# Another order of the conditioning groups, and units of x between their parts

### What is the reference?

```python
sc = jax.nn.silu(c)
mod = (jnp.einsum('bd,de->be', sc, w_ada[l]) + b_ada[l])[:, None, :]
sh_m, sc_m, gt_m, sh_f, sc_f, gt_f = jnp.split(mod, 6, axis=-1)
h = rms_norm(x, g_mix[l]) * (1 + sc_m) + sh_m
u = jnp.einsum('btd,de->bte', h, w_in[l]) + b_in[l]
...
x = x + gt_m * mix
h2 = rms_norm(x, g_ffn[l]) * (1 + sc_f) + sh_f
ff = jnp.square(jax.nn.relu(jnp.einsum('btd,df->btf', h2, w_up[l])))
x = x + gt_f * jnp.einsum('btf,fd->btd', ff, w_down[l])
```

### What was edited?

The groups are loaded in the order 0, 2, 1, 3: place `g` holds the columns of group `ADA_ORDER[g]`, and `group_out` writes the rows of `mod` that belong to it. So the two plain groups now give the first half of the shift and the first half of the scale, and after them half of the scales (depths 0 to 511) is computed, with a semaphore of its own. x's tiles are issued as (0, 1), (2, 3), none, (4 to 8) behind the four places instead of (0), (1, 2), (3), (4 to 8). Units 0 to 3 are transposed ahead of the split groups' parts on TensorE, and on ScalarE and VectorE they stand between the parts of the third and of the fourth place. The other half of the scales comes after the fourth place, then units 4 to 15. The normalizations of the late tiles move within the queues. The buffer of the four groups becomes four buffers with gaps of 256 elements.

```diff
@@ -70,6 +70,7 @@
 ADA0 = 4
 ADA_PLAIN = 2
+ADA_ORDER = (0, 2, 1, 3)
 LATE = ADA_G - ADA0 - ADA_S
 ROW_L = 4 * (ADA0 + ADA_S)
@@ -151,10 +152,12 @@
                     [("x2", [P, NT, D], F32)])
         conv_a, smp_prod, gel, x2 = rx["conv_a"], rx["smp_prod"], rx["gel"], rx["x2"]
-        rh = shared([("ada0", [P, ADA0, KD, GW], F32)],
+        rh = shared([("ada0_0", [P, KD, GW], F32), ("ada_pad0", [P, GW // 2], F32), ("ada0_2", [P, KD, GW], F32),
+                     ("ada_pad1", [P, GW // 2], F32), ("ada0_1", [P, KD, GW], F32), ("ada_pad2", [P, GW // 2], F32),
+                     ("ada0_3", [P, KD, GW], F32)],
                     [("tmp_a", [P, KD, TOK], F32), ("tmp_b", [P, KD, TOK], F32)],
                     [("act_hi", [P, KD, TOK], F32R), ("act_lo", [P, KD, TOK], F32R)])
-        ada0, act_hi, act_lo = rh["ada0"], rh["act_hi"], rh["act_lo"]
+        ada0, act_hi, act_lo = [rh[f"ada0_{i}"] for i in range(ADA0)], rh["act_hi"], rh["act_lo"]
         tmp_a, tmp_b = rh["tmp_a"], rh["tmp_b"]
         rw = shared([("ld_sa", [120, 2, WA], F32), ("ld_c", [9, 2, D], F32),
@@ -222,7 +225,7 @@
         xt_done, mf_a, mf_d, mh_a, mh_d = (sem(n) for n in ("xt_done", "mf_a", "mf_d", "mh_a", "mh_d"))
         nhi_done, nlo_done = sem("nhi_done"), sem("nlo_done")
         nlo_even, nlo_odd = sem("nlo_even"), sem("nlo_odd")
-        sc_done = sem("sc_done")
+        sc_done, sc_half = sem("sc_done"), sem("sc_half")
         hi_ready, lo_ready = sem("hi_ready"), sem("lo_ready")
         strip_a, strip_b = sem("strip_a"), sem("strip_b")
         evac_a, evac_b = sem("evac_a"), sem("evac_b")
@@ -341,12 +344,13 @@
             sp.wait_ge(c_in, 32)
             for g in range(ADA0):
                 for h in range(2):
-                    sp.dma_start(ada0[:, g, 4 * h:4 * h + 4, :],
-                                 wada_v[:, 4 * h:4 * h + 4, g * GW:(g + 1) * GW]).then_inc(ada0_in[g][h], 16)
+                    at = ADA_ORDER[g] * GW
+                    sp.dma_start(ada0[g][:, 4 * h:4 * h + 4, :],
+                                 wada_v[:, 4 * h:4 * h + 4, at:at + GW]).then_inc(ada0_in[g][h], 16)
                 if g == ADA0 - 1:
                     for s in range(2):
                         load_piece(0, s, win_v[:, :, s * WA:s * WA + P], True)
-                for t in ((0,), (1, 2), (3,), (4, 5, 6, 7, 8))[g]:
+                for t in ((0, 1), (2, 3), (), (4, 5, 6, 7, 8))[g]:
                     load_x(t)
             sp.wait_ge(nlo_even, KD + 1)
             sp.wait_ge(nlo_odd, KD)
@@ -742,9 +746,10 @@
             def group_out(g, bank, col):
                 act.wait_ge(ada_tr, g + 1)
+                row = 4 * (ADA_ORDER[g] if g < ADA0 else g)
                 for i in range(4):
-                    last = act.activation(mod[:, bass.ds(4 * g + i, 1), :], ps[:, bank, col + 9 * i:col + 9 * i + 9].unsqueeze(1),
-                                          ACT.Identity, bias=par[:, bass.ds(C_BADA + i + 4 * g, 1)])
+                    last = act.activation(mod[:, bass.ds(row + i, 1), :], ps[:, bank, col + 9 * i:col + 9 * i + 9].unsqueeze(1),
+                                          ACT.Identity, bias=par[:, bass.ds(C_BADA + i + row, 1)])
                 last.then_inc(ada_evac, 1)
             def ada_split(m, i):
@@ -765,7 +770,7 @@
                 g, i = ADA_PLAIN + e // 4, e % 4
                 act.wait_ge(ada0_in[g][i // 2], 16)
                 wait(act, ada0_free, e - 3)
-                act.activation(ada_h[:, e % 4, :], ada0[:, g, 2 * i:2 * i + 2, :].rearrange("p a b -> p (a b)"),
+                act.activation(ada_h[:, e % 4, :], ada0[g][:, 2 * i:2 * i + 2, :].rearrange("p a b -> p (a b)"),
                                ACT.Copy).then_inc(ada0_hi, 1)
             def norm_x(t):
@@ -784,49 +789,55 @@
             act.activation(sp[:, 3, :], sp[:, 2, :], ACT.Ln).then_inc(k_done, 1)
             norm_x(1)
             rows9(0)
+            group_out(0, 0, P)
+            norm_x(2)
+            rows9(1)
+            group_out(1, 0, P + 36)
+            norm_x(3)
+            def unit_full(u):
+                k, cols, bank = unit(u)
+                act.wait_ge(xt_done, u + 1)
+                wait(act, nlo_even, u // 2 - 1)
+                act.activation(xu[:, u % 4, :], ps[:, bank, :], ACT.Identity, scale=sc_m[:, k, 0:1],
+                               bias=mod[:, M_SHM + k, 0:1]).then_inc(mf_a, 1)
+            def unit_high(u):
+                k, cols, _ = unit(u)
+                act.wait_ge(mf_d, u // 2 + 1)
+                act.activation(act_hi[:, k, cols], xu[:, u % 4, :], ACT.Copy).then_inc(mh_a, 1)
             for e in range(4):
                 ada0_high(e)
-            group_out(0, 0, P)
-            norm_x(2)
-            norm_x(3)
-            rows9(1)
+            act.wait_ge(sc_half, 1)
+            unit_full(0)
+            unit_full(2)
+            unit_high(1)
+            unit_high(3)
             for e in range(4, 8):
                 ada0_high(e)
-            group_out(1, 0, P + 36)
             act.wait_ge(ada0_free, 4)
             group_rows(2, 6)
             strip_hi(0, 0, strip_a, 0)
             strip_hi(1, 1, strip_b, 0)
             group_out(2, 0, P + 72)
+            norm_x(4)
             act.wait_ge(ada0_free, 8)
             group_rows(3, 7)
-            norm_x(4)
             group_out(3, 0, P + 108)
             norm_x(5)
             act.wait_ge(sc_done, 1)
...
-            unit_full(0)
-            for p in range(KD):
+            unit_full(4)
+            for p in range(2, KD):
                 if p < KD - 1:
                     unit_full(2 * p + 2)
                 unit_high(2 * p + 1)
-                if p < 2:
-                    norm_x(6 + p)
-                if p == 4:
+                if p == 2:
+                    norm_x(6)
+                    norm_x(7)
+                if p == 5:
                     norm_x(8)
             act.wait_ge(mf_d, KD + 1)
             act.activation(act_hi[:, :, SEQ:TOK], xs, ACT.Copy).then_inc(mh_a, 1)
@@ -1198,11 +1209,11 @@
             dve.wait_ge(c_silu, 1)
             dve.tensor_tensor(stk[:, :, C_LO:C_LO + 9], c_t[:, :, :],
                               stk[:, :, 0:9].bitcast(F32), ALU.subtract).then_inc(c_cp, 1)
-            def scales(dst, row0, col):
-                g = par[:, col:col + KD].unsqueeze(2).broadcast_to([P, KD, 9])
-                dve.scalar_tensor_tensor(out=dst[:, :, :], in0=mod[:, row0:row0 + KD, :], scalar=1.0,
-                                         in1=g, op0=ALU.add, op1=ALU.mult).then_inc(sc_done, 1)
+            def scales(dst, row0, col, k0, k1, done):
+                g = par[:, col + k0:col + k1].unsqueeze(2).broadcast_to([P, k1 - k0, 9])
+                dve.scalar_tensor_tensor(out=dst[:, k0:k1, :], in0=mod[:, row0 + k0:row0 + k1, :], scalar=1.0,
+                                         in1=g, op0=ALU.add, op1=ALU.mult).then_inc(done, 1)
             def scale_rows(n, t, src, dst):
@@ -1268,21 +1279,17 @@
             dve.tensor_scalar(k4[:, 1, :], ln_, -4.0, None, ALU.mult).then_inc(k_done, 2)
             dve.tensor_scalar(hb[:, 0, :], par[:, C_BGA:C_BGA + J], 0.5, None, ALU.mult).then_inc(k_done, 2)
             dve.tensor_scalar(hb[:, 1, :], par[:, C_BGX:C_BGX + J], 0.5, None, ALU.mult).then_inc(k_done, 2)
-            for e in range(4):
-                ada0_low(e)
             for h in range(2):
                 dve.wait_ge(sa_tr, h + 1)
                 dve.tensor_copy(ga_s[:, :, 4 * h:4 * h + 4, 0:KA - 1],
                                 ps[:, 2 + h, 0:480].rearrange("p (j b s) -> p j b s", j=J, s=KA - 1)).then_inc(sa_cp, 1)
             scale_x(2)
+            dve.wait_ge(ada_evac, 2)
+            scales(sc_m, M_SCM, C_GMIX, 0, KD // 2, sc_half)
             scale_x(3)
-            for e in range(4, 8):
-                dve.wait_ge(ada0_free, e - 3)
+            for e in range(4):
                 ada0_low(e)
-            scale_x(4)
-            dve.wait_ge(ada_evac, ADA0)
-            scales(sc_m, M_SCM, C_GMIX)
-            dve.wait_ge(sc_done, 1)
+            dve.wait_ge(sc_half, 1)
             def unit_full(u):
@@ -1292,19 +1299,42 @@
                 dve.tensor_scalar(xu[:, u % 4, :], ps[:, bank, :], sc_m[:, k, 0:1], mod[:, M_SHM + k, 0:1],
                                   ALU.mult, ALU.add).then_inc(mf_d, 1)
-            scale_x(5)
-            unit_full(1)
-            for p in range(KD):
+            def unit_low(p):
+                k, cols, _ = unit(2 * p)
+                dve.wait_ge(mh_d, p + 1)
+                dve.tensor_tensor(act_lo[:, k, cols], xu[:, 2 * p % 4, :], act_hi[:, k, cols].bitcast(F32),
+                                  ALU.subtract).then_inc(nlo_even, 1)
+            def unit_high(p):
                 k, cols, _ = unit(2 * p)
                 dve.wait_ge(mf_a, p + 1)
                 dve.tensor_copy(act_hi[:, k, cols], xu[:, 2 * p % 4, :]).then_inc(mh_d, 1)
-                if p in (1, 2):
-                    scale_x(5 + p)
```

(80 more changed lines are left out.)

### Where does the old version spend its time?

One profiled execution on the slowest core, in us unless ns is written; L12 is line 12 of the kernel. 1 busy time (PEld: TensorE's weight loads), 2 busy tenths in 40 slices (PEclk: granted clock), 3 DMA queues, 4 the chain that ended last, 5 costly groups with the idle time before them and its releaser, 6 DMA issues.

```text
span 1215.2 us, 16606 instructions
## 1 busy us (share of the span) xinstructions
PE 1167.9 (96%) x6099; PEld 1043.9 (86%) x6099; DVE 959.7 (79%) x1087; ACT 415.9 (34%) x707; POOL 537.2 (44%) x331
## 2 busy tenths in 40 slices
PE   6699999999899999999999999999999999999995
PEld 2588999988698889899898898898898898898894
DVE  1759999996896656768778878878878778778778
ACT  4842344323872434132231231231231231231226
POOL 0227778532521101747633534534534534534525
PEclk9798999999969999999999999999999999999998
DMA  9523343321515101121021121121120120120113
GB/s 297 194 70 103 109 120 104 109 66 52 167 62 182 35 1 35 35 66 39 1 71 35 35 69 34 35 69 32 37 69 28 41 69 25 44 69 20 49 52 147
DMA packets 80813, 87.39 MB, mean 72 GB/s; under 512 B 3816, under 2 KB 61440, under 8 KB 80771
## 3 DMA queue, kind: packets, MB, share of 16 engines
q1 hardware_dynamic: 78949, 85.82, 23.0%
q10 hardware_dynamic: 1822, 1.00, 0.3%
HBM read 81.72 MB, written 5.08 MB: 71 GB/s over the span
## 4 chain that ended last, share of the span: by engine, by line
PE 69%; DVE 13%; issue 12%; ACT 3%; DMA 2%; DVEq 1%; SPq 1%; ACTq 0%
PE ps L1918 12%; PE ps L1915 12%; PE ps L1916 12%; PE ps L2018 6%; PE ps L2020 6%; PE ps L2019 6%; PE ps L1759 3%; PE ps L1761 3%; PE ps L1760 3%; DVE ps L1361 2%; DMA ada<-in_w_ada 2%; DVE ps L1509 2%; DVE ps L1514 1%; DVE x L1518 1%; DVE ps L1513 1%
## 5 line engine op out<-in xcount | busy, mean ns | idle before, releaser
L625 POOL TENSOR_TENSOR w_lo<-raw,w_hi 128x1024 fp32r<-128x1024 f32 (+1 forms) x52 | 99.6, 1927 | 264.5 <-ACT w_hi L1119 178.4
L1509 DVE TENSOR_TENSOR ps<-ps,gt_p 128x1024 f32<-128x1024 f32 x136 | 167.6, 1232 | 46.1 <-PE ps L1918 46.0
L1915 PE MATMUL ps<-wd_hi,ff_hi 128*128 128x512 f32 x512 | 199.4, 389 | 0.0
L1916 PE MATMUL ps<-wd_lo,ff_hi 128*128 128x512 f32 x512 | 199.4, 389 | 0.0
L1759 PE MATMUL ps<-act_hi,w_hi 128*128 128x384 f32 (+1 forms) x528 | 176.3, 334 | 5.5 <-POOL w_lo L467 4.6
L1760 PE MATMUL ps<-act_lo,w_hi 128*128 128x384 f32 (+1 forms) x528 | 173.3, 328 | 0.0
L1761 PE MATMUL ps<-act_hi,w_lo 128*128 128x384 f32 (+1 forms) x528 | 173.3, 328 | 0.0
L1511 DVE TENSOR_TENSOR x<-x,ps 128x1024 f32<-128x1024 f32 x136 | 166.1, 1221 | 4.7
L1918 PE MATMUL ps<-wd_hi,ff_lo 128*128 128x512 f32 x512 | 157.8, 389 | 0.0
L1361 DVE SCALAR_TENSOR_TENSOR ps<-ga,caw,ps 128x1024 f32<-128x1024 f32 x112 | 134.2, 1283 | 0.0
L467 POOL TENSOR_TENSOR w_lo<-raw,w_hi 128x1024 fp32r<-128x1024 f32 x22 | 53.3, 2435 | 176.5 <-ACT w_hi L733 98.4
(11 more groups left out here) (300 smaller groups left out, 2367.1 us busy)
## 6 DMA issues: line engine op xcount, KB each, us to landing
raw<-in_w_up SPq DMA_DIRECT2D x32, 512.0 KB, 4.3
raw<-in_w_down SPq DMA_DIRECT2D x32, 512.0 KB, 3.4
raw_ada<-in_w_ada SPq DMA_DIRECT2D x24, 512.0 KB, 3.8
ada<-in_w_ada SPq DMA_DIRECT2D x8, 1024.0 KB, 14.9
x<-in_x_prompt SPq DMA_DIRECT2D x16, 512.0 KB, 8.3
raw<-in_w_in SPq DMA_DIRECT2D x16, 512.0 KB, 5.3
raw<-in_w_out SPq DMA_DIRECT2D x8, 512.0 KB, 3.4
ada_late<-in_w_ada SPq DMA_DIRECT2D x8, 512.0 KB, 4.9
```

What stands on the lines that cost most here:

```text
L625: pool.tensor_tensor(dst, src, high.bitcast(F32), ALU.subtract).then_inc(sum_lo, 1)
L1509: dve.tensor_tensor(src, src, gt_p[:, :], ALU.mult).then_inc(gated, 1)
L1915: mm(out, ah, wh, start=(k == 0), stop=False)
L1916: mm(out, ah, wl, start=False, stop=False)
```

### How fast was the old version?

| | before |
|---|---|
| time, median of 3 runs (lowest to highest) | 1220.25 us (1219.41 to 1220.95) |
| the profiled execution's own time | 1217.03 us |
| its span in the profile | 1215.2 us |
| PE busy | 1167.9 us (96%) |
| DVE busy | 959.7 us (79%) |
| ACT busy | 415.9 us (34%) |
| POOL busy | 537.2 us (44%) |
| mean granted TensorE clock | 0.979 |
| HBM read, written | 81.72 MB, 5.08 MB |

### What happened to the run time?

New time over old: 1.0031, so close to no change.

| | before | after |
|---|---|---|
| time, median (lowest to highest) | 1220.1 us (1217.57 to 1222.34), 9 runs | 1223.41 us (1221.39 to 1226.43), 9 runs |
| ratio to before, 95% interval | | 1.0031 (1.0020 to 1.0041) |
| the profiled execution's own time | 1217.03 us | 1224.79 us |
| its span | 1215.2 us | 1223.0 us |
| PE, DVE, ACT, POOL busy | 1167.9, 959.7, 415.9, 537.2 us | 1170.4, 958.7, 415.6, 539.2 us |

The kernel became slower by 0.31%, 2.4 to 5.0 us by the interval. Busy time hardly moved; the time is lost in waits.

A forecast was written before the change was run, and what follows sets the result against it. The prediction took handoffs between ScalarE, VectorE and TensorE to bound the stretch before the first projections, with delays carrying through almost whole. 7.1 us lost and 4.4 gained gave +2.7, so 1222.9 us, range 1218 to 1227.

The forecast's parts named there:

- the sum: Ahead of the first projections: 7.1 us lost before the second scales, 4.4 gained after them, +2.7 us in all.
- The first products are gated by the stage before them, and a delay there carries through: Before the first projections no engine is at its peak; a delay from TensorE's product start at 63.29 us carries through almost whole.
- Two pairs of units fewer after the scales shorten that stretch from 14.4 to 10 us, a gain of 4.4: Scales to first product: two pairs remain of four, with two normalizations and 4.24 us of transposes; 10 us, gain 4.4.
- The scales come at 56 us, 7 later: Second scales, after the last low part and tile 5's scaling: at about 56 us, 7 later than before.
- the forecast 49.5: End of VectorE's last low part: eight low parts take 9.3 us, two pairs between them some 4.5; near 49.5 us.
- the first low part: VectorE's first low part, behind tiles 2 and 3 and two group outputs: at 35.5 us instead of 29.5.
- the two pairs between the parts: Two pairs of units between the low parts, full, high and low parts with POOL contention: some 4.5 us added.
- The mis-sized term: Last low part to second scales: product, row copy, transposes, group output, normalization and scaling of tile 5, 5.5 to 7 us.
- The waits for transfers are filled, but ScalarE now waits for TensorE's small transposes: ScalarE ahead of the first split part: transfer waits of 1.72 and 0.89 us filled, waits for small transposes added, unpriced.

### Why was the prediction right, and where a step of it failed?

The prediction was 1222.9 us (1218 to 1227), slower, against 1223.41 us measured, a ratio of 1.0031 (1.0020 to 1.0041). Its path was right: the loss arises ahead of the first products and carries through. That the number came so near is in part luck: the sum put the first product 2.7 us later, in the trace it came 4.72 us later, and 3.3 us of that show in the medians.

The main cause of the loss: the change makes ScalarE copy out the rows of a group and, soon behind in its queue, write the output of the same group, which first needs TensorE's transposes of these rows. ScalarE stood idle there four times, 2.63, 1.14, 1.88 and 1.15 us, and everything behind in its queue came later by it; the 2.6 us of waits for transfers that the change filled are less than that. For the first two groups, the plain ones, the experiment shows it. The normalizations of tiles 2 and 3, which stand in the same queue anyway, were put into these two gaps (with tile 3's scaling ahead of the first half of the scales on VectorE, which was not run by itself). The two waits fell from 3.77 to 1.05 us, the parts behind them started 2.7 us earlier, and the time went back to before: ratio 1.0000 (0.9991 to 1.0009). In its trace the first product came 3.39 us earlier, at 64.62 us; more than 2.7 us because TensorE made the fourth place's products at 2.4 GHz in that execution and at 1.2 GHz in that of the changed kernel (0.39 and 0.63 us each), which took 1.35 us off the third wait. The same swap at the last two groups gave nothing more that could be measured (0.9996, 0.9986 to 1.0005, first product at 65.14 us): there ScalarE then waited for the second scales instead.

Point by point:

- *The first products are gated by the stage before them, and a delay there carries through.* Right. The first product came 4.72 us later and VectorE's convolution 4.84 us later, and the median grew by 3.3 us (2.4 to 5.0).
- *Two pairs of units fewer after the scales shorten that stretch from 14.4 to 10 us, a gain of 4.4.* The size was right (9.91 us), the reason only in part. With all four pairs put behind the second scales and all else as changed, the stretch was 12.9 us; so the two pairs are worth 3.0 us, and the scales then came 3.3 us earlier. At the first product moving the units had next to no net effect (0.33 us). That run took 1.0052 (1.0038 to 1.0066) of the time of before, and 1.0035 (1.0025 to 1.0046) with the units' transposes moved back too; neither can be told with certainty from the changed kernel's 1.0031, and neither is better.
- *The scales come at 56 us, 7 later.* They came at 58.10, 9.26 later. The last low part ended at 48.98 us, near the forecast 49.5, because two errors cancelled: the first low part came at 36.23 instead of 35.5 us, and the two pairs between the parts took 3.5 instead of 4.5 us. The mis-sized term is what follows it, forecast at 5.5 to 7 us and measured at 9.12. The queue at the end has tile 4 ahead of the last row copy, tile 5 ahead of the scales, and the two waits of 1.88 and 1.15 us; with the fourth place's products at 2.4 GHz (in the run with the first two waits filled) it was 7.98 us. But with the old order at that end the scales came 2.43 us earlier and the first product only 0.91, so this error costs less than it looks.
- *What the sum missed.* It was made up at the second scales, and it took the split of the fourth pair of units for what starts the products. In every trace the first product starts 4.6 to 5.7 us after VectorE begins to scale tile 7 (57.57 to 63.29 us before, 63.25 to 68.01 after): TensorE's queue has the transposes of units 8 to 13, which hold tile 7, ahead of the first products, and VectorE's queue has tile 7's scaling ahead of that split (which ended at 67.76 us after, so there the two end together). Tile 7 is normalized on ScalarE; up to there ScalarE's work grew by 1.2 us and its idle time by 5.1.
- *The waits for transfers are filled, but ScalarE now waits for TensorE's small transposes.* The prediction named this without a price, and put the delay of the first low part down to it and to the tiles and outputs that stand ahead of the parts. That work alone was not the cost: it is in the queue in any order, and with the third place's parts put back ahead of the outputs and tiles, the units wholly back and x issued as before, the time stayed at 1.0034 (1.0022 to 1.0046). There ScalarE again waited 2.60 us for transfers, and 4.46 us ahead of three of the four outputs.
- *The transfers.* The load order alone, in the old queues, made ScalarE wait 3.98 us instead of 2.61 for the third place, and the first product came 1.8 us later in its trace; its median did not differ measurably (1.0006, 0.9996 to 1.0016). In the changed kernel the parts come after their data has landed, and issuing x's tiles as before moved the first product by 0.01 us.

Left open: each start is read from one execution, and the median differences do not follow them to the microsecond (with the first two waits filled the first product is still 1.33 us later than before, and the time is the same). Part of this is the clock, which differs between executions of one kernel. Sorted afterwards by mean granted clock, the kernel with the load order alone took 1217.96 to 1218.98 us in its six executions at 0.979, the kernel before beside it 1217.26 to 1217.42 us in five, so its later start may cost a microsecond that the medians hide. The return of the time holds at equal clock: with the first two waits filled, the four executions at 0.976 took 1219.72 to 1219.80 us, the eleven of the kernel before beside them 1219.25 to 1220.61 us.

### What carries over to other kernels?

Where one engine hands a small result to another and needs the answer back, put work that is due anyway between the two instructions in its queue; a reorder that makes them neighbours turns the round trip into idle time. Before pricing a move, find the instruction that the next stage waits for last in every trace (here tile 7's scaling, not the scales), and count work and idle time on the queue that leads up to it. A filled gap pays only where the engine does not wait for the next result instead: filling the first two brought the work behind them 2.7 us forward and the time back to before, filling the last two nothing that could be measured.

### What did the runs show of the hardware?

With x's tiles issued as in the kernel before and all else as changed, the second plain product ended 0.8 us earlier, and yet nothing came earlier: in the stretch from 31.20 to 33.10 us TensorE's granted clock was 0.50 (1.2 GHz) in that run and 1.00 (2.4 GHz) in the changed kernel, after the same 2.68 us of idle time, and the eight small transposes took 1.87 us instead of 1.05. The busy time of that stretch, with the granted clock in the last column but two, in that run and then in the changed kernel:

```profile
31.20:33.10 1.90, 1.85 (x9) 1.83 (x9) 0.50 (x1) 0.00 (x0) 0.00 (x0) 0.50 1.03 388
```

```profile
31.20:33.10 1.90, 1.06 (x9) 1.04 (x10) 0.92 (x2) 0.77 (x2) 0.00 (x0) 1.00 1.04 386
```

The clock also accounts for 2.9 of the 7.8 us by which the two profiled executions differ; the medians differ by 3.3. At the first products for the layer norm's mean TensorE had waited 1.79 us before and 3.02 us after; then it worked at 2.4 GHz before and at 1.2 GHz after (granted clock 1.00 from 258.20 to 260.60 us, 0.50 from 263.00 to 268.40 us), which makes the delay 7.7 instead of 4.84 us. The kernel with the load order alone had the same fall: it was 1.81 us behind the profile of before at the first of these products and 4.71 us at the third product behind them, with a median that did not differ measurably; the one with the units behind the fourth place's parts lost nothing there (1.84 us of waiting, then 2.85 us for the eight products, as before). So this part is not a fixed price of the change; whether the change makes such a fall more frequent is open. The Trainium skill, "TensorE: Matmul & The Clock Gate", Part 1, says that the throttled clock is the default and that activity releases it; these rows agree in that 0.50 stood behind idle time of 2.68 us and 3.02 us, but the same 2.68 us was followed by either level.
